# The weight-block sums of the second feed-forward, moved from VectorE's program to GpSimd's

## The edit

The function `w_sums` and its calls leave VectorE's program. GpSimd's program gets the same four instructions. Its first call, for block 2, stands behind the loads that follow blocks 0 and 1 and behind a wait for the first sum of `hT` (`ts` 1). The call for block j+1 stands ahead of the loads that follow block j. What is computed and the order of VectorE's other work stay the same.

```diff
--- before.py
+++ after.py
@@ -1071,22 +1071,6 @@
             o = e.tensor_tensor(out=out[:, c0:c1, :], in0=in0[:, c0:c1, :], in1=in1[:, c0:c1, :], op=ALU.subtract)
             o.then_inc(*up("ts", key))
 
-        def w_sums(j):
-
-            a, u = (ring[ring_slot.get(("f2", part, j), 0)] for part in "gu")
-            for part in "gu":
-                e.wait_ge(*at(f"slot{ring_slot.get(('f2', part, j), 0)}", ("f2", part, j)))
-            a, u = cols(a), cols(u)
-            s1, s2, s4 = wsum[j % 2]
-            if j >= 4:
-                e.wait_ge(*at("pr", (j - 2, "p3")))
-            e.tensor_tensor(out=s1, in0=u[:, 0:8, :], in1=u[:, 8:16, :], op=ALU.add).then_inc(*up("ws", (j, 1)))
-            e.wait_ge(*at("ws", (j, 1)))
-            e.tensor_tensor(out=u[:, 0:8, :], in0=a[:, 0:8, :], in1=u[:, 0:8, :], op=ALU.subtract).then_inc(*up("ws", (j, 3)))
-            e.tensor_tensor(out=s2, in0=s1, in1=a[:, 0:8, :], op=ALU.subtract).then_inc(*up("ws", (j, 2)))
-            e.wait_ge(*at("ws", (j, 2)))
-            e.tensor_tensor(out=s4, in0=a[:, 8:16, :], in1=s2, op=ALU.subtract).then_inc(*up("ws", (j, 4)))
-
         def ffn2():
             def plain(j, tb):
                 key = ("f2", "u", j, tb)
@@ -1105,7 +1089,6 @@
             e.wait_ge(*at("ts", 2))
             for c in (0, 4):
                 t_sum(T4, B21, T2, c, c + 4, 4 if c else "4a", 4)
-            w_sums(2)
             plain(0, 1)
             plain(1, 1)
             for c in (0, 4):
@@ -1117,8 +1100,6 @@
             for j in range(2, NJ):
                 h1, h2, h5 = half[j % 2]
                 out = act2[j % 8]
-                if j + 1 < NJ:
-                    w_sums(j + 1)
                 for what, g, m, tb in seven(j):
                     if what == "p2":
                         e.wait_ge(*at("cp", (j, 1)))
@@ -1363,6 +1344,22 @@
                     e.wait_ge(*at("gate", ("ya", 7, 1, 1)))
                 src = load_of(tag)
                 e.dma_start(out=ring[s][:, 0:src.shape[1]], in_=src).then_inc(*up(f"slot{s}", tag, 16))
+
+        def w_sums(j):
+
+            a, u = (ring[ring_slot.get(("f2", part, j), 0)] for part in "gu")
+            for part in "gu":
+                e.wait_ge(*at(f"slot{ring_slot.get(('f2', part, j), 0)}", ("f2", part, j)))
+            a, u = cols(a), cols(u)
+            s1, s2, s4 = wsum[j % 2]
+            if j >= 4:
+                e.wait_ge(*at("pr", (j - 2, "p3")))
+            e.tensor_tensor(out=s1, in0=u[:, 0:8, :], in1=u[:, 8:16, :], op=ALU.add).then_inc(*up("ws", (j, 1)))
+            e.wait_ge(*at("ws", (j, 1)))
+            e.tensor_tensor(out=u[:, 0:8, :], in0=a[:, 0:8, :], in1=u[:, 0:8, :], op=ALU.subtract).then_inc(*up("ws", (j, 3)))
+            e.tensor_tensor(out=s2, in0=s1, in1=a[:, 0:8, :], op=ALU.subtract).then_inc(*up("ws", (j, 2)))
+            e.wait_ge(*at("ws", (j, 2)))
+            e.tensor_tensor(out=s4, in0=a[:, 8:16, :], in1=s2, op=ALU.subtract).then_inc(*up("ws", (j, 4)))
 
         def ada_tile(i, kc):
 
@@ -1438,7 +1435,11 @@
         for j in range(2):
             for part in "gu":
                 load(("rel", ("f2", part, j)))
+        e.wait_ge(*at("ts", 1))
+        w_sums(2)
         for j in range(2, NJ):
+            if j + 1 < NJ:
+                w_sums(j + 1)
             load(("rel", ("f2", "g", j)))
             load(("rel", ("f2", "u", j)))
             if j >= GD:
```

## The computation

```python
def swiglu(h, w_gu, w_down):
    g, u = jnp.split(h @ w_gu, 2, axis=-1)
    return (jax.nn.silu(g) * u) @ w_down

def reference(x, c, ...):
    ...
        h = modulate(rms_norm(x, g_ffn2[l]), mod[:, 6], mod[:, 7])
        x = x + 0.5 * mod[:, 8] * swiglu(h, w_ffn2_gu[l], w_ffn2_down[l])
```

## Baseline

| | before |
| --- | --- |
| time, median of 3 runs (lowest to highest) | 2766.87 us (2765.19 to 2832.47) |
| time of the profiled execution | 2765.51 us |
| its span, slowest core | 2764.0 us |
| TensorE busy | 2570.3 us (93%) |
| VectorE busy | 1459.0 us (53%) |
| ScalarE busy | 703.0 us (25%) |
| GpSimd busy | 808.1 us (29%) |
| share of TensorE in the chain that ended last | 87% |
| share of VectorE in that chain | 4% |

### Profiler output for the unedited kernel

The page is one execution under the profiler, slowest core; times in us unless marked ns, Lnnn a source line. Parts: engine busy times, 40 slices in busy tenths (PEclk is TensorE's granted clock), DMA queues, the critical chain, the costliest instruction groups (busy, mean ns, idle before and its releaser), DMA issues.

```text
span 2764.0 us, 42258 instructions; the slowest of 8 cores (2756.5 to 2764.0 us)
## 1 busy us (share of the span) xinstructions
PE 2570.3 (93%) x14099; PEld 1326.0 (48%) x14099; DVE 1459.0 (53%) x2347; ACT 703.0 (25%) x938; POOL 808.1 (29%) x649
## 2 busy tenths in 40 slices
PE   0489999999999999999669999998999999999999
PEld 0246666666666666445324444443444444444444
DVE  0121566666666666553553555326566665665666
ACT  1343322333322320375440000115111111111110
POOL 1147667676767660002440000000000000000000
PEclk9889999999999999999879999998999999999999
DMA  9999898888898985052214454452544544445443
GB/s 210 180 154 142 133 136 134 135 135 136 131 141 129 142 128 84 16 102 48 35 31 69 69 84 76 78 92 46 92 78 83 91 74 88 88 74 91 84 77 137
DMA packets 76527, 280.23 MB, mean 101 GB/s; under 512 B 8608, under 2 KB 9248, under 8 KB 76064
## 3 DMA queue, kind: packets, MB, share of 16 engines
q0 software_dynamic: 71136, 257.46, 58.2%
q1 hardware_dynamic: 5184, 20.07, 2.1%
HBM read 526.53 MB, written 8.39 MB: 194 GB/s over the span
## 4 chain that ended last, share of the span: by engine, by line
PE 87%; DVE 4%; DMA 3%; issue 2%; ACT 2%; another core or an unknown queue 1%; SPq 0%; POOL 0%; DVEq 0%; ACTq 0%; POOLq 0%
PE ps L431 24%; PE ps L502 18%; PE ps L409 15%; PE ps L512 10%; PE ps L714 8%; PE ps L588 4%; PE ps L718 4%; DMA xT_s<-xT 1%; PE ps L384 1%; DMA ring<-w_gb 1%; DVE xT_s L1063 1%; PE ps L492 1%; PE ps L397 0%; DVE sumA L1259 0%
## 5 line engine op out<-in xcount | busy, mean ns | idle before, releaser
L1063 DVE SCALAR_TENSOR_TENSOR xT_s<-ps,der,xT_s 128x384 f32<-128x384 f32 (+2 forms) x1456 | 884.8, 659 | 260.2 <-PE ps L409 148.1
L431 PE MATMUL ps<-hT,ring 128*128 128x384 bf16 x4128 | 689.5, 326 | 0.0
L431 PEld LDWEIGHTS ps<-hT,ring 128*128 128x128 bf16 x4128 | 403.7, 98 | 266.8 <-issue 1.2
L1375 POOL TENSOR_TENSOR acc<-prod,acc 128x2048 f32<-128x2048 f32 x98 | 443.5, 4526 | 154.0 <-ACT prod L829 153.5
L409 PE MATMUL ps<-act,ring 128*128 128x384 bf16 (+2 forms) x2112 | 366.2, 326 | 0.0
L512 PE MATMUL ps<-act,ring 128*128 128x512 bf16 x1408 | 336.5, 379 | 0.0
L1172 DVE TENSOR_TENSOR act<-sg,ps 128x384 bf16<-128x384 f32 x132 | 73.0, 553 | 430.9 <-PE ps L431 389.4
L409 PEld LDWEIGHTS ps<-act,ring 128*128 128x128 bf16 x2112 | 201.8, 98 | 142.8 <-issue 0.3
L502 PE MATMUL ps<-hT,ring 128*128 128x512 bf16 x1008 | 238.1, 379 | 0.9 <-DVE act L1095 0.9
L714 PE MATMUL ps<-hT,ring 128*128 128x512 bf16 x1024 | 233.1, 381 | 4.5 <-ACT mixedT L947 3.0
L1365 POOL DMA_DIRECT2D ring<-w_f_down x88 | 47.0, 534 | 615.3 <-PE ps L502 479.4
(11 more groups left out here) (138 smaller groups left out, 2021.3 us busy)
## 6 DMA issues: line engine op xcount, KB each, us to landing
ring<-w_f_gu POOLq DMA_DIRECT2D x176, 512.0 KB, 8.0
ring<-w_ada POOLq DMA_DIRECT2D x144, 512.0 KB, 11.1
ring<-w_f_down POOLq DMA_DIRECT2D x88, 512.0 KB, 6.7
xT_s<-xT SPq DMA_DIRECT2D x16, 576.0 KB, 41.5
ring<-w_ga POOLq DMA_DIRECT2D x16, 512.0 KB, 6.2
ring<-w_up POOLq DMA_DIRECT2D x16, 512.0 KB, 6.3
ring<-w_gb POOLq DMA_DIRECT2D x16, 512.0 KB, 6.3
ring<-w_o POOLq DMA_DIRECT2D x16, 512.0 KB, 6.0
```

Source lines behind the costliest of these rows:

```text
L431: o = e.matmul(banks[b][:, 0:n], tiles[part, j][:, kc, :], hT[:, kc, b0:b1], start=kc == 0, stop=kc == 15)
L1063: e.scalar_tensor_tensor(out=xT[:, m, b0:b1], in0=banks[b][:, 0:b1 - b0], scalar=gate_v[gate][:, m:m + 1], in1=xT[:, m, b0:b1], op0=ALU.mu ...
L1375: e.tensor_tensor(out=accb if kc == 15 else acc, in0=prod, in1=acc, op=ALU.add).then_inc(*up("acc", (i, kc)))
```

## Expected

TensorE was taken to bound the kernel where the change acts, so relieving VectorE gains 0 and the entry stall costs 8.9 us: 2766.9 + 8.9 - 0 = 2775.8 us, set at 2775 for shorter waits, range 2770 to 2785.

## Measured

The kernel needs nearly the same time, 0.47% more.

| | before | after |
| --- | --- | --- |
| time, median (lowest), 6 runs each | 2765.95 us (2764.71) | 2778.9 us (2778.36) |
| ratio, 95% interval | | 1.0047 [1.0031, 1.0063] |
| time of the profiled execution | 2765.51 us | 2778.76 us |
| its span, slowest core | 2764.0 us | 2777.2 us |
| TensorE busy | 2570.3 us | 2572.2 us |

The kernel became slower by 0.47%, about 13 us. The six runs of before contain the three shown earlier.

What follows compares the result with a forecast made beforehand.

Steps and rivals of the forecast that it cites:

- TensorE bounds the steady stage, so relief of VectorE brings nothing: From 1990 to 2740 us TensorE is busy 750.00 of 750 us; taking four 0.69 us sums per block off VectorE gains 0.
- GpSimd keeps up in the steady blocks: Blocks after the entry: four sums take 10.3 us, within 12 us a block without down matmuls, then 19 us.
- The first product that reads a sum (p5 of block 2) moves by 8.9 us: Entry: first sums wait behind loads, run from 1946.2 to about 1956.6; the product begun at 1947.74 moves about 8.9 us.
- All behind p5 moves by that and no more; a little comes back: After the entry: everything behind the first product reading sums shifts by about 8.9 us; shorter waits may return a little.
- the 0.8 us that was taken off for waits that might shorten: Behind the entry stall: waits may shorten and give a little back, so the sum of 2775.8 us became 2775 us.
- the median of before that the sum started from: Whole kernel before the change: 2766.9 us, the starting time to which 8.9 us were added.
- A transfer is delayed by some 5 us without harm: GpSimd's loads in the blocks: sums delay a transfer by some 5 us, in a ring fetched about three blocks ahead.
- The way to the other side: Steady blocks: sums of 5.5 us, 22 against 19 us; 41 blocks wait 3 us each, about 2900 us; chance 0.05.

## Review

### Why the prediction was right, and the terms that it lacked

The main cause of the loss is one stall. GpSimd runs its program in order, and the first four sums (block 2) stand in it behind loads that wait for the plain products of blocks 0 and 1. They start when those products end, 0.2 us after TensorE has begun the first product of block 2 (p1), and take 10.1 us. The second product (p5) reads the sums, so TensorE idles for 8.7 us, once. With the first sums alone given back to VectorE, and those of the other 41 blocks left on GpSimd, the kernel took 2765.05 us beside 2765.32 us of the kernel before. With the first sums alone on GpSimd it took 2776.37 us. So the whole loss lies in the first call; in the changed kernel itself 780.17 us pass from the fourth product of block 2 to the last run of matmuls, against 780.16 us before the change. And it lies in the place of that call, not in GpSimd's speed alone: with all sums on GpSimd and the first four put ahead of those loads, p5 followed p1 by 1.72 us, as before the change.

Point by point:

- *TensorE bounds the steady stage, so relief of VectorE brings nothing.* Right. VectorE's busy time in 750 us fell from 463 to 363 us and TensorE's stayed at 750.00.
- *GpSimd keeps up in the steady blocks, at an estimated 2.6 us a sum and 10.3 us for four.* Right in outcome, the size too large there: 2.12 us a sum, 9.0 us from the first to the end of the fourth, in a period of 19.0 us from block to block. The estimate lay on a line through two other GpSimd groups of before, float32 inputs and other shapes.
- *The first product that reads a sum (p5 of block 2) moves by 8.9 us.* Measured 8.88 us on core 3 (the time from the start of p1 to that of p5 went from 1.72 to 10.60 us). The mechanism was right; the size fits by luck, through two errors that cancel: two of the four sums took 2.11 us, under the 2.6 us of the forecast, and two took 2.76 and 2.91 us, because VectorE was making sums of `hT` at the time (two instructions of 2048 elements in 4.28 us in place of 2.35 us). Four came to 10.1 us, forecast 10.3.
- *All behind p5 moves by that and no more; a little comes back.* This is the step that failed. Nothing came back, and 2.0 us were added: the clock fell to its lower level during the idle time and stayed there for the eight matmuls of p5 and part of the next eight, 1.64 + 0.38 us (granted clock 0.50 from 1958.0 to 1961.4 us, 0.81 to 1963.5, then 1.00). With the idle time filled by 40 matmuls whose result nobody reads, the eight ran in 1.89 us each time, at a granted clock of 1.00, and the time from p1 to the end of the kernel fell from 829.5 to 827.4 us. The trace of before had the same thing in sight: a mean granted clock of 0.82 from 1928 to 1945 us, behind a wait of 5.73 us. By the Trainium skill, "TensorE: Matmul & The Clock Gate", "Part 1: The HAM clock gate", an idle array runs at 1.2 GHz until activity releases it to 2.4 GHz; the trace agrees, with 421 ns from one 512-column matmul to the next behind the stall (3.37 us for eight) and 216 ns otherwise.
- *The time: 2775 us, 2770 to 2785; measured 2778.9 us.* Of the 3.9 us between, 2.0 are the clock, about 1.6 the later arrival of the slowest core at the entry, which a repetition of the same kernel did not show (2777.0 us, beside 2764.83), and some 0.4 fall in the last 33 us of the kernel (0.65 on core 3, where the last run of matmuls begins 12.36 us later than before and the span ends 13.0 us later). Two smaller errors nearly cancel: the 0.8 us that was taken off for waits that might shorten did not come, and the median of before that the sum started from, 2766.9 us, was 0.9 us above that of all six runs.
- *A transfer is delayed by some 5 us without harm.* Right: 4.3 us (9.5 us from one load to the next in place of 5.2), and no wait of TensorE for a transfer in feed-forward 2.
- *The way to the other side, sums of 5.5 us beside VectorE on the same memory.* It did not come about in the steady stage, where GpSimd's sums keep to 2.12 us, but its mechanism is real where the two engines' work meets: see the last section.

The 0.4 us at the end of the kernel are only described. From the start of the last run of matmuls to the end of the span the eight cores take 32.6 to 33.1 us before (median 32.8), 33.1 to 33.5 in the changed kernel (33.2) and 32.8 to 33.3 in its repetition (33.0), so it is hardly larger than the scatter. In this stretch VectorE pauses for 0.46 us between two of its own steps, two steps from its end, which the trace of before has not. The pause is there in each kernel whose VectorE program is short of 168 or 164 sums, with four sums given back it stands three steps earlier and costs nothing (32.5 to 33.3 us, median 32.7), and with only four of the sums missing it is gone. That would fit a pause that belongs to a place in VectorE's stream of instructions, but no experiment was made for it, and that it makes the 0.4 us is not shown.

### What to carry to other kernels

Work moved to an engine that also issues loads inherits that engine's order: look up what the last instruction ahead of it waits for, and compare that moment with its first consumer, since a fill at the entry can cost all that the steady stage leaves free. Price an idle gap of TensorE as the gap plus the matmuls behind it at the lower clock, by a stretch of the same trace where that happened. And before the first work is moved earlier, see what the partner engine runs there: with the first sums put ahead of the loads on GpSimd the stall was gone, but they ran beside VectorE's normalisation, TensorE waited for its second half 11.1 us in place of 5.7, and the kernel took 2772.81 us, so that about half of the 11 us came back.

### What the runs showed of the hardware

In these runs VectorE and GpSimd stretch each other when they overlap and the VectorE instruction has both tensor inputs in SBUF. A normalisation step of 512 float32 elements took 2.60 us in place of 0.74 us (first sums ahead of the loads); a bfloat16 sum of 1024 elements on VectorE 2.42 to 2.60 us in place of 0.69 us (first sums alone on GpSimd); two sums of 2048 elements 4.28 us in place of 2.35 us (changed kernel); GpSimd's own sums 2.4 to 2.9 us in place of 2.12 us. Instructions of VectorE that take one input from PSUM keep their time beside GpSimd's sums (0.75 us in the changed kernel for `xT_s<-ps,der,xT_s` at 2200.16 in the steady block, inside a sum that ran from 2199.44 to 2201.57). The steady blocks of the changed kernel are free of it since VectorE's one instruction there with two SBUF inputs (`act<-half,half`, at 2208.65) starts 4.5 us after GpSimd's last sum. The Trainium skill, "SBUF — State Buffer", "Who interferes with whom", has this as a rule: the second of two SBUF inputs of VectorE comes through the read interface that GpSimd's reads share, and the shared pair of ports is an exclusive lock. These traces agree as to which pairs meet; in them both sides grew, VectorE by up to 1.9 us an instruction and GpSimd by up to 0.8 us.
